# Differential and stick-breaking attention in one decoder layer: unit 0 behind its tokens, values stationary, one block for both stages, row slots over dead tiles

### What is the reference?

```python
h = concat([meta_tokens, x])                     # 16 + 1024 rows of 1024
hn = rmsnorm(h, norm_mix_g)
qa, ka, va, qb, kb, vb, ga, gb = split(hn @ w_in)
qa, ka = rope(qa), rope(ka)
# 8 differential heads: two softmax maps, a = p0 - lam * p1, then a @ va
# 16 stick-breaking heads: a = exp(log_sigmoid(z) + sum of log_sigmoid(-z) of later keys), then a @ vb
oa = rmsnorm(oa, subln_g) * (1 - lam_init)
merged = sigmoid(ga) * (oa @ w_out_a) + sigmoid(gb) * (ob @ w_out_b)
h = h + merged @ w_out
h = h + square(relu(rmsnorm(h, norm_mlp_g) @ w_up)) @ w_down
return rmsnorm(h, norm_final_g)[:, 16:]
```

### What does the change do?

- Unit 0: the products are interleaved with the token transposes (`FIRST_PRODUCTS`, `TURN_BEHIND`), values first; own rows come last; the transposes use two pairs of banks; the reciprocal root is a power on POOL. B's scores of unit 0 and its A turns move into unit 1 (`PE_FIRST`, `PE_SECOND`), with their own orders on ACT and DVE.
- Values of B are stationary: one matmul per tile and head with high and low probabilities side by side (256 columns). The result is transposed and doubled; DVE folds it (`fold_b`), ACT shifts its upper half (`shift_b`), DVE adds (`sum_b`). B0 and B1 share one place in the bank.
- The meta tile of the values takes high and low rows as one stationary block from unit 1 on (`meta_stack`): 16 matmuls for 24, then `meta_shift` on ACT and `meta_add` on DVE.
- `att` has a fifth buffer for B1; its sigmoids come before the last value tile's copy. The key split moves behind the last A turn.
- One block holds both stages. Row slots 0 and 1 go over the score buffers and tables' memory, the others into blocks of 128 columns of the dead token tiles (`RowSlots`); slots 0 to 7 are loaded during unit 7 and the gates; slots 0 and 1 and B's output are split there, B's rows needing no transposes.
- All low parts of row slots on DVE. The order of steps: up products run two ahead of down products; two halves are cut in "front" and rest.
- The MLP norm's factor is put into the ReLU's scale, so that the transposes of `hm` wait only for the multiplication by the gain. The last norm is made in two halves.

```diff
+LOADS_BEHIND = {1: (0, 1), 3: (2,), 5: (3,)}
+SPLITS_BEHIND = {0: (0, 1), 2: (2,), 3: (3,)}
+FIRST_ORDER = (4, 5, 2, 3, 0, 1)
-REST_BUF = {"B0": 3, "B1": 0}
+REST_BUF = {"B0": 3, "B1": 4}
+PE_SECOND = {
+    (0, 1): [("scores", "w", "B0", 0)],
+    (1, 0): [("scores", "w", "B1", 0)],
+    (1, 1): [("turn", "w", "A", 0)],
+    (2, 0): [("turn", "w", "A", 1), ("values", "w", "A", 0)],
+    (2, 1): [("turn", "w", "A", 2), ("values", "w", "A", 1)],
+    (3, 0): [("turn", "u", "q", 0)],
+    (3, 1): [("turn", "w", "B0", 0), ("values", "w", "A", 2)],
...
+FIRST_PRODUCTS = [P_V, P_V + 1, P_V + 2, P_KA, P_KB, P_V + 3, P_KA + 1, P_KB + 1, P_V + 4, P_KA + 2, P_KB + 2, P_V + 5, P_Q, *range(P_V + 6, PRODUCTS)]
+TOKENS_FOR = {P_KA: 3, P_KB: 3, P_KA + 1: 6, P_KB + 1: 6, P_KA + 2: 8, P_KB + 2: 8, P_Q: KEY_TILES} | {P_V + t: t for t in range(KEY_TILES)}
+TURN_BEHIND = {P_V: 2, P_V + 1: 3, P_V + 2: 4, P_KA: 5, P_KB: 6, P_V + 3: 7, P_KB + 1: 8, P_V + 4: 9}
...
+        def tile(x, t):
+            return x[:, :, key_col(t):key_col(t) + P]
+
+        self.gates = [tile(hn_raw, HN_GATES)[:, g * KT:(g + 1) * KT, :] for g in range(2)]
+        self.high = [blocks(table_high[:, :, :].rearrange("p t c -> p (t c)")[:, 0:WIDE]), tile(hn_high, HN_HIGH)]
+        self.low = stacks(first_low)
+        self.first_raw, self.raw = stacks(first_raw), [tile(hn_raw, 1 + i) for i in range(RAW2 - 2)]
...
+        def load_row_slot(n):
+            if n >= 2:
+                sp.wait_ge(v_done, KEY_TILES * (UNITS - 1) + n)
+            sp.dma_start(rows.place(n), rows.weights(n, a)).then_inc(rows.sem(n), 16)
+        
+        load_w(FIRST_GATE + 3)
+        sp.wait_ge(scored, 3 * (len(HEADS) * (UNITS - 1) + 2))
+        load_row_slot(0)
...
+                if u and t == 0:
+                    x = meta_stack[:, k, :]
+                    pe.matmul(out, x, lo(slot, k % 4, 2 * P), start=(k == 0), stop=False)
+                    mm = pe.matmul(out, x, hi(slot, k % 4, 2 * P), start=False, stop=(k == KT - 1))
+                    continue
...
-                            h = int(what[1])
-                            out = ps[:, O_BANK, (2 + h) * P:(3 + h) * P].rearrange("p (x c) -> p x c", c=HD)
-                            val = v[:, t, 1, :, h * HD:(h + 1) * HD]
-                        pe.matmul(out, at_lo[:, ring, x * P:(x + 1) * P], val, start=(t == 0), stop=False)
-                        mm = pe.matmul(out, at_hi[:, ring, x * P:(x + 1) * P], val, start=False, stop=(t == KEY_TILES - 1))
+                    out = ps[:, O_BANK, 2 * P:4 * P].rearrange("p (x c) -> p x c", x=2)
+                    val = v[:, t, 2 + int(what[1]), :, :].rearrange("p x c -> p (x c)")
+                    mm = pe.matmul(out, val, at[:, ring, :, q], start=(t == 0), stop=(t == KEY_TILES - 1))
...
+        def fold_b(u, h):
+
+            whole, _ = fold_place(h)
+            dve.wait_ge(valued, VALUE_NO[u, f"B{h}", GROUPS - 1] + 1)
...
+            dve.tensor_reduce(whole, ps[:, O_BANK, 2 * P:4 * P].rearrange("p (x c) -> p c x", x=2), AXX, ALU.add).then_inc(b_folded, 1)
...
+        def sum_b(u, h):
+            whole, low = fold_place(h)
+            dve.wait_ge(b_shifted, 2 * u + h + 1)
+            dve.tensor_tensor(outs[h * HD:(h + 1) * HD, 1, u * P:(u + 1) * P], whole[0:HD, :], low, ALU.add).then_inc(b_summed, 1)
...
+    steps = halves("ub", 0) + [("half", "ub", 1, 0)] + turn_of("oa", 0) + turn_of("oa", 1) + [("half", "ub", 1, 1)] + halves("ua", 0)
+    steps += [("half", "ua", 1, 0)] + turn_of("m", 0) + [("half", "ua", 1, 1), ("half", "wo", 0, 0)] + turn_of("m", 1)
+    steps += [("half", "wo", 1, 0), ("half", "wo", 0, 1), ("front", "wo", 1, 1)] + turn_of("hm", 0) + [("half", "wo", 1, 1)]
+    steps += [("front", "up", 0, 0)] + turn_of("hm", 1) + [("half", "up", 0, 0), ("half", "up", 1, 0), ("half", "up", 0, 1), ("half", "up", 1, 1)]
+    steps += [("half", "up", 2, 0)] + turn_of("r", 0) + [("half", "up", 2, 1)]
     for f in range(1, FC):
-        steps += halves("up", f) if f > 1 else []
+        steps += halves("up", f + 1) if 1 < f < FC - 1 else []
         steps += [("half", "dn", f - 1, 0)] + turn_of("r", f) + [("half", "dn", f - 1, 1)]
...
+        sp.wait_ge(gate_done, GATE_PRODUCTS)
                 for n in range(RAW2, N):
                     load_w(n)
...
+            act.activation(relu[:, f % 2, :], ps[:, no % 4, :], ACT.Relu, scale=rstd[:, 0:1]).then_inc(relued, 1)
...
-                for n in range(N):
-                    if by_pool(n):
-                        pool.wait_ge(w_hi_done, n + 1)
-                        pool.tensor_tensor(low_part(n), wide_raw(n), high_part(n), ALU.subtract).then_inc(w_lo_pooled, 1)
```

More of the change, by code:

```diff
@@ L1000, in stage_finish @@
+def stage_finish(nc, block, s, ps, a, outs, o_ssum, o_gain, x_rows, minus_half, ident, rows, attended, out, stored):
+    gate_done, gate_copied, masked, o_squared, last_lo_done = attended
+    gates = rows.gates
     FC = D_FF // BANK
@@ new lines, in stage_finish @@
+    w_hi, w_lo = s.sb("f_hi", [P, RING2 - 2, WIDE], F32R), s.sb("f_lo", [P, RING2 - 2, WIDE], F32R)
+    more_raw = s.sb("f_raw", [P, 2, WIDE])
+    last_gain, gain = s.sb("f_last_gain", [P, D]), s.sb("f_gain", [P, D])
+    merged = s.sb("f_merged", [P, D])
+    high = rows.high + [blocks(w_hi[:, i, :]) for i in range(2)]
+    low = rows.low + [blocks(w_lo[:, i, :]) for i in range(2)]
+    rows.raw.extend(blocks(more_raw[:, i, :]) for i in range(2))
+    o_mean, o_rstd = s.sb("f_o_mean", [P, UNITS]), s.sb("f_o_rstd", [P, UNITS])
@@ new lines, in stage_finish, with splits_behind @@
+    gained, first_scaled, last_scaled = s.sem("f_gained"), s.sem("f_first_scaled"), s.sem("f_last_scaled")
+    source = {"oa": outs[:, 0, :], "m": merged[:, :], "hm": y[:, :]}
+    slot_used, count = [], 0
+    def splits_behind(at):
+        if at + 1 < len(steps) and steps[at + 1][0] == "turn":
+            return []
+        first = at
+        while steps[first][0] == "turn":
+            first -= 1
+        if steps[first][0] == "front":
+            return []
+        return [slot_of[steps[first][1:]] + RING2]
@@ new lines, in stage_finish, with high_part @@
+    for x, g, i in using:
+        last = x != "dn" and i == 1
+        count += not last
+        slot_used.append((done, product_no[x, g] + 1) if last else (w_used, count))
+    wo = slot_of["wo", 0, 0] + RING2
+    LOW_SPLITS = {("ub", 0, 1): (), ("oa", 1, 0): (5, 6), ("ua", 0, 0): (), ("ua", 0, 1): (8,), ("m", 0, 0): (9,), ("ua", 1, 1): (10,),
+                  ("m", 1, 0): (11, 12), ("wo", 1, 0): (), ("wo", 0, 1): (wo + 1,), ("wo", 1, 1): (wo + 2,), ("up", 0, 0): (wo + 3, wo + 4)}
+    def high_part(n):
+        return high[n % RING2]
@@ new lines, in low_part, with split_done, turned_rows, _ @@
+    def low_part(n):
+        return low[n % RING2]
+    def split_done(n):
+        return w_lo_done, n + 1
+    def turned_rows(x, g, i):
+        c = g % 2 * BANK
+        return wide[x][i][:, c:c + BANK]
+    @block.sync
+    def _(sp):
+        def load_w(n):
+            if n >= RAW2 + 2:
+                sp.wait_ge(*split_done(n - RAW2))
+            sp.dma_start(rows.place(n), rows.weights(n, a)).then_inc(rows.sem(n), 16)
+        sp.wait_ge(gate_done, GATE_PRODUCTS)
+        for n in range(RAW2, N):
+            load_w(n)
+            if n == RAW2 + 1:
+                sp.dma_start(gain[:, :], a["norm_mlp_g"].broadcast_to([P, D])).then_inc(gain_loaded, 16)
+        sp.dma_start(last_gain[:, :], a["norm_final_g"].broadcast_to([P, D])).then_inc(last_gain_loaded, 16)
+        for half in range(2):
+            c = slice(half * BANK, (half + 1) * BANK)
+            sp.wait_ge((first_scaled, last_scaled)[half], 1)
+            sp.dma_start(out[:, c], y[:, c]).then_inc(stored, 16)
+        sp.wait_ge(stored, 32)
@@ L1361, in row_slots @@
     slots += [wide(w_out, k0, c * BANK) for k0 in (0, 4) for c in range(2)]
-    slots += product(w_up, 0)
+    slots += [wide(w_up, k0, c * BANK) for k0 in (0, 4) for c in range(2)] + product(w_up, 2)
     for f in range(D_FF // BANK):
-        slots += product(w_up, f + 1) if f + 1 < D_FF // BANK else []
+        slots += product(w_up, f + 2) if 0 < f < D_FF // BANK - 2 else []
         slots += [wide(w_down, 4 * f, c * BANK) for c in range(2)]
```

2265 lines of the change are left out of this document (1258 added, 1007 removed), and 40 rows, old and new, of tables (PE_AFTER, PE_LATER, PE_SECOND).

### What does the profiler show before the change?

The page is one execution under the profiler, slowest core; times in us unless marked ns, Lnnn a source line. Parts: engine busy times, 40 slices in busy tenths (PEclk is TensorE's granted clock), DMA queues, the critical chain, the costliest instruction groups (busy, mean ns, idle before and its releaser), DMA issues. The chain is left out here.

```text
span 800.6 us, 11733 instructions; the slowest of 8 cores (795.8 to 800.6 us)
## 1 busy us (share of the span) xinstructions
PE 713.8 (89%) x4712; PEld 662.7 (83%) x4712; DVE 499.8 (62%) x677; ACT 393.2 (49%) x597; POOL 156.5 (20%) x101
## 2 busy tenths in 40 slices
PE   2588999998998999999899999989999678789995
PEld 1377899998998999999899989989987566568783
DVE  4844665755766465475656547656668695476774
ACT  5733354444445344345444534444366654467671
POOL 0002013013102201300310130031010252255460
PEclk9999899999999999999999999999999798799999
DMA  8343012103103100310310031031038999779930
GB/s 277 124 143 96 27 43 87 56 2 119 41 27 107 53 28 26 98 57 7 115 45 28 29 95 62 1 115 45 2 132 263 340 333 346 250 258 327 325 131 26
DMA packets 23278, 93.78 MB, mean 117 GB/s; under 512 B 4008, under 2 KB 7080, under 8 KB 17592
## 3 DMA queue, kind: packets, MB, share of 16 engines
q1 hardware_dynamic: 23224, 93.04, 35.5%
HBM read 88.24 MB, written 0.52 MB: 111 GB/s over the span
## 5 line engine op out<-in xcount | busy, mean ns | idle before, releaser
L402 PE MATMUL banks<-w_lo,hn_hi 128*128 128x256 f32 (+1 forms) x576 | 163.4, 284 | 0.0
L404 PE MATMUL banks<-w_hi,hn_hi 128*128 128x256 f32 (+1 forms) x576 | 162.7, 282 | 0.0
L403 PE MATMUL banks<-w_hi,hn_lo 128*128 128x256 f32 (+1 forms) x576 | 162.7, 282 | 0.0
L389 PE MATMUL banks<-hn_hi,w_lo 128*128 128x344 f32 (+1 forms) x384 | 127.2, 331 | 3.9 <-DVE hn_lo L748 3.1
L390 PE MATMUL banks<-hn_lo,w_hi 128*128 128x344 f32 (+1 forms) x384 | 124.4, 324 | 0.0
L391 PE MATMUL banks<-hn_hi,w_hi 128*128 128x344 f32 (+1 forms) x384 | 124.1, 323 | 0.0
L1214 DVE TENSOR_TENSOR f_lo<-wide_slots,f_hi 128x2048 fp32r<-128x2048 f32 x30 | 90.1, 3016 | 27.0 <-ACT f_hi L1156 27.0
L403 PEld LDWEIGHTS banks<-w_hi,hn_lo 128*128 128x128 f32 (+1 forms) x576 | 102.9, 179 | 2.0
L404 PEld LDWEIGHTS banks<-w_hi,hn_hi 128*128 128x128 f32 (+1 forms) x576 | 102.9, 179 | 1.7
L402 PEld LDWEIGHTS banks<-w_lo,hn_hi 128*128 128x128 f32 (+1 forms) x576 | 102.8, 178 | 1.5
L1156 ACT ACTIVATE f_hi<-wide_slots 128x2048 fp32r<-128x2048 f32 x44 | 84.1, 1912 | 26.9 <-PE banks L1139 23.6
(11 more groups left out here) (168 smaller groups left out, 1413.8 us busy)
## 6 DMA issues: line engine op xcount, KB each, us to landing
wide_slots<-in_w_rows SPq DMA_DIRECT2D x44, 1024.0 KB, 9.3
w_raw<-in_w_units SPq DMA_DIRECT2D x58, 512.0 KB, 4.0
rope<-rope SPq DMA_DIRECT2D x64, 43.0 KB, 1.9
att<-in_x SPq DMA_DIRECT2D x4, 512.0 KB, 9.4
rope<-in_w_units SPq DMA_DIRECT2D x3, 512.0 KB, 3.5
mask<-in_w_units SPq DMA_DIRECT2D x3, 512.0 KB, 3.9
rope<-rope SPq DMA_DIRECT2D x32, 44.0 KB, 2.1
outs<-in_x SPq DMA_DIRECT2D x2, 512.0 KB, 12.0
```

What stands on the lines that cost most here:

```text
L389: pe.matmul(out, lo(slot, k, P), x_hi, start=(k == 0), stop=False)
L402: pe.matmul(out, x_hi, lo(slot, k % 4, 2 * P), start=(k == 0), stop=False)
L403: pe.matmul(out, x_lo, hi(slot, k % 4, 2 * P), start=False, stop=False)
L404: mm = pe.matmul(out, x_hi, hi(slot, k % 4, 2 * P), start=False, stop=(k == KT - 1))
```

### What were the times without the change?

| | |
|---|---|
| median of 3 runs | 802.88 us (802.48 to 803.56) |
| profiled execution, span of its slowest core | 800.6 us |
| other cores' spans | 795.8 to 800.5 us |
| PE busy | 713.8 us, 89% |
| DVE busy | 499.8 us, 62% |
| ACT busy | 393.2 us, 49% |
| POOL busy | 156.5 us, 20% |
| HBM read | 88.24 MB |

### What happened to the run time?

Run time went down by 11.8%.

| | before | after |
|---|---|---|
| median | 803.22 us (4 runs, 802.48 to 805.67) | 709.51 us (4 runs, 707.19 to 770.52) |
| profiled execution, its span | 800.6 us | 707.19 us, 705.4 us |
| PE busy | 713.8 us, 89% | 677.9 us, 96% |
| DVE busy | 499.8 us, 62% | 507.1 us, 72% |
| ACT busy | 393.2 us, 49% | 393.0 us, 56% |

The ratio is 0.8817, with a 95% interval of 0.8789 to 0.8846: 94 us less, where I had forecast 706 us. (Executions in which one die was slowed are left out of ratios; of the changed kernel's four these are 709.97 and 770.52 us, so its ratio rests on two.) The total held, but not every term of it.

What follows compares the result with a forecast made beforehand. TensorE was taken as the bound from 40.6 to 623.5 us, waiting for tokens before and with DMA full from 623.5 to 690.0. 152 + 378 + 28.5 + 138.5 + 6.3 + 2.3 = 706 us; range 690 to 757.

Steps and rivals of the forecast that it cites:

- Unit 0 behind its tokens: Start to unit 1's last A turn: products between token transposes bring that cut to 152 us instead of 181.76.
- Steady units: Six middle periods: 67.29 us less gaps, B values and meta tile gives 62.2, plus 0.8 allowance; 6 x 63.0 = 378.
- rival C: DVE late in many units, so old gaps stay and the row stage waits: 725 to 745 us; chance 0.14.
- Gates: Stage between units and rows: 31.88 us before, less gaps and B saving, plus 1 us for splits and outputs: 28.5.
- less two gaps: In the gates: both recurring waits for DVE's low parts vanish, 2.4 us off 31.88.
- Row stage: 44 row slots in one block: TensorE 127.5 us plus 11 charged is 138.5, where before took 169.9.
- I charge 11 us: Row stage: allowance for first splits, merge and norm, and the clock behind them, on top of TensorE's 127.5 us.
- I take the low end as likeliest: Row stage: a slot in 512-byte pieces costs 3.05 us, of a range 3.05 to 5.6.
- rival B: Row stage: short pieces bind at 5.1 to 5.6 us a short slot, total 743 to 756 us; chance 0.31.
- DVE's low parts: Row stage: 42 low parts, all on DVE, 2.28 us each alone, take 96 us; DVE stays below TensorE.
- Tail: End of the kernel: 7.17 us before, 6.3 without the root's round trip over ACT.
- The estimate of 3.6 us a slot: Row stage: by the skill's three cycles a piece a short slot takes 3.6 us and the total stays.

Runs made afterwards that it cites:

- e_first: Changed kernel with all ten token transposes ahead of the first product again, unit 0's value and key splits behind the token loop: 727.9 us against 709.23.
- e_pool: Changed kernel with every third low part of the row stage made by GpSimd again: 723.69 us, ratio 0.8994 to the kernel before.
- e_best: Changed kernel with longer row-slot pieces and, in unit 1, the turned queries' low part ahead of the first keys' low parts: 705.67 us against 709.23.
- e_quad: Changed kernel with row slots 2 to 5 as 2 KB pieces and 6 and 7 as 1 KB: 711.38 us, ratio 0.885 to the kernel before.
- before_short: Kernel before with every row slot loaded as 2048 pieces of 512 bytes instead of 128 of 8 KB: 817.09 us against 803.77.

### Why the forecast held, and which terms missed

**Unit 0 behind its tokens**: 152 forecast, 147.9 measured. The mechanism is shown by `e_first`. It lies 4.9 above my gapless 143.0; the gaps come to some 7 us on core 4, the largest 3.17, and 9 had been allowed.

**Steady units**: my own sum without an allowance was 62.2, and 61.71 came, so the 0.8 "for new waits" was not needed. Term by term: B values 1.93 forecast, 1.89 shown; meta tile 0.94, 0.86 shown; gaps 2.24, 2.77 shown when their order is put back. With the three measured terms 67.29 - 1.89 - 0.86 - 2.77 = 61.77, against the 61.71 that came. That folds and shifts are hidden is seen in TensorE's 370.00 of 370.00 us, and rival C's old gaps don't exist.

**Gates**: 28.5 forecast, 32.2 on core 4 at a clock of 0.92, 30.8 on core 3 at the full clock. The step that failed is "less two gaps": one remains, 1.72 us on core 3 and 1.74 on core 4 before the first B0 values, released by VectorE, whose queue holds a scan and two splits ahead of that low part, one of them at 3.05 us on core 3. I put what core 4 takes above core 3 down to its clock; no run tests that.

**Row stage**: 138.5 forecast, 147.0 measured on the slowest core and 137.1 to 147.0 over all, and here two terms were mis-sized against each other. "I charge 11 us" for splits, merge and norm: without a stream all gaps of the stage are 2.3 us, and the stage takes 132.5 us. "I take the low end as likeliest" for the short rows: some 3.6 us a short slot by the estimate above, not 3.05. I had put the point from which the stream doesn't fit at 3.7 us; it binds below that on a full-clock core, with TensorE at 25.79 of 30 us. My reading is that without the 11 us of stalls TensorE asks for slots faster than I had it. So rival B's mechanism is real on those cores, and its sign, a DMA share of 1.00 through the row stage, came, at 295 to 314 GB/s between 600 and 650 us in place of 190 to 250; the price is 5 to 9 us instead of 37 to 50, as its copies' 20 ns were not the pieces'. On the cores at 0.81 a limit binds that my sum had only as "and the clock behind them": 512-column matmuls 0.263 us apart (seven steps, core 4) instead of 0.232, which over 528 is 16 us.

```profile
638.12 0.43 PE L1506 MATMUL banks<-f_lo,f_rt 128*128 128x512 f32 x1
...
639.96 0.43 PE L1507 MATMUL banks<-f_hi,f_rt 128*128 128x512 f32 x1
```

With the 132.5 of the stage's own work, less the 1.9 us of gaps that core 4 doesn't have, this gives the 147.0 that came. So my sum held no price for the clock and none for the stream, and the 11 us allowed for stalls, of which 2.3 came, covered part of it.

**DVE's low parts**: 2.28 us alone was taken from the earlier trace rows, 2.29 came, and `e_pool` shows what it is worth that GpSimd makes none: 14 us.

**Tail**: 6.3 forecast, 8.0 on core 4 and 7.5 on core 6. I took off a round trip to ScalarE; the root still crosses from VectorE to GpSimd and back, and the add, the square and the gain stand ahead of it.

**The estimate of 3.6 us a slot** by the Trainium skill, "DMA: Bandwidth & Descriptors", section "Why small descriptors are slow": the runs agree (some 3.6 us in the changed kernel). My conclusion from it, that the total would stay as it is, did not come on the full-clock cores, where the stream costs 5 to 9 us.

### What carries over to other kernels?

When a stage is freed of one limit, look for the next one at the same height: here a stream of short pieces, and on some cores a lower granted clock, gave nearly the same time on cores of one chip, and halving the bytes or lengthening the pieces alone showed next to nothing in the median. Compare cores in one profile before believing a median that didn't move. Charge allowances for stalls once: an allowance that doesn't come makes the engine ask for its data earlier, so the bound of the supply has to be worked out again without it.

### What did the runs show of the hardware?

- Cores with the same program and the same bytes were granted 1.00 and 0.81 in the same 50 us (`e_best`, cores 2 and 0), both busy without a gap. Half the bytes didn't bring the clock back to 1.00 on core 0 of the first chip (0.89, where all the bytes had 0.83 in `e_quad`). In the attention units, busy for 370 of 370 us, core 4 had 1.00. What decides is open. The granted clock goes by pairs of cores: between 600 and 650 us of `e_best` it is 0.81 on cores 0, 1, 6 and 7 and 1.00 on cores 2 to 5, and in the changed kernel 0.81 on cores 4 and 5 and 1.00 on the other six.
- Blocks of 512 bytes moved 295 GB/s where 8 KB rows moved 333, and 2 KB with 1 KB pieces, a quarter of the slots in 8 KB rows, 319.
- A load of 2048 pieces holds SyncE's queue much longer than one of 128. The same eight loads at the same place took 4.50 us to issue in the kernel before and 29.21 in `before_short` (core 0), 3.65 us each, about what a short slot takes to load. In the changed kernel it is 8.30 us for two (core 6, at 513.25) against 1.22 for two of longer pieces in `e_best`, core 2, where the gate slots behind them then waited in the queue instead (10.21 us for three).

```profile
609.52 29.21 SPq L323 DMA_DIRECT2D wide_slots<-in_w_rows  x8
```

```profile
513.25 8.30 SPq L443 DMA_DIRECT2D hn_raw<-in_w_rows  x2
```

```profile
509.82 1.22 SPq L460 DMA_DIRECT2D hn_raw<-in_w_rows  x2
511.08 10.21 SPq L407 DMA_DIRECT2D w_raw<-in_w_units  x3
```

- VectorE is slowed beside GpSimd on small operations too: the two key parts above took 3.50 us while GpSimd multiplied (98.08 to 101.26 us on core 6), and 1.03 to 1.06 for the next such pairs, between 108 and 122 us, when GpSimd was idle.
